# HGRN2's state carried once per 128-token tile instead of twice, with decays counted from the tile's middle

**Profiler page.** One profiled execution on the slowest core, in us unless ns is written; L12 is line 12 of the kernel. 1 busy time (PEld: TensorE's weight loads), 2 busy tenths in 40 slices (PEclk: granted clock), 3 DMA queues, 4 the chain that ended last, 5 costly groups with the idle time before them and its releaser, 6 DMA issues.

```text
span 930.1 us, 18134 instructions; the slowest of 8 cores (924.0 to 930.1 us)
## 1 busy us (share of the span) xinstructions
PE 875.1 (94%) x5986; PEld 520.7 (56%) x5986; DVE 424.8 (46%) x634; ACT 446.0 (48%) x819; POOL 294.9 (32%) x310
## 2 busy tenths in 40 slices
PE   2668999999899999899999999999999999999996
PEld 2336766567666675665456545654455445644762
DVE  3645666676667657422135222432166215621512
ACT  4667777777777765532136312641254124411421
POOL 1202654565444544332015300531045103610210
PEclk9989999999999999899999999999999999999999
DMA  8980799999994019466656994698549965894793
GB/s 252 337 294 24 92 139 127 132 141 114 145 115 76 7 32 327 151 236 231 234 179 229 310 315 150 220 300 307 188 162 317 308 223 184 259 306 160 236 319 122
DMA packets 36845, 186.04 MB, mean 200 GB/s; under 512 B 4498, under 2 KB 6802, under 8 KB 22292
## 3 DMA queue, kind: packets, MB, share of 16 engines
q1 hardware_dynamic: 31876, 166.01, 54.3%
q0 software_dynamic: 4880, 18.88, 17.6%
HBM read 185.92 MB, written 36.70 MB: 239 GB/s over the span
## 4 chain that ended last, share of the span: by engine, by line
PE 83%; DMA 6%; ACT 4%; issue 3%; DVE 2%; POOL 1%; SPq 0%; DVEq 0%; ACTq 0%; POOLq 0%
PE ps L1039 25%; PE ps L1019 25%; PE ps L723 10%; PE ps L733 9%; PE ps L915 5%; DMA wf<-w_in 4%; DMA xt<-x 2%; PE ps L986 1%; ACT win L1466 1%; PE ps L934 1%; PE ps L809 1%; PE ps L729 1%; PE ps L890 1%; PE ps L959 1%; PE ps L744 0%
## 5 line engine op out<-in xcount | busy, mean ns | idle before, releaser
L1039 PE MATMUL ps<-wring,aT 128*128 128x512 bf16 x1088 | 240.1, 379 | 0.0
L1019 PE MATMUL ps<-h2T,wring 128*128 128x384 bf16 (+1 forms) x1488 | 233.7, 317 | 0.0
L694 POOL TENSOR_TENSOR aT<-rl 128x384 bf16<-128x384 f32 (+1 forms) x96 | 83.2, 868 | 366.4 <-ACT rl L1701 365.9
L1019 PEld LDWEIGHTS ps<-h2T,wring 128*128 128x128 bf16 x1488 | 144.3, 98 | 81.5
L1039 PEld LDWEIGHTS ps<-wring,aT 128*128 128x128 bf16 x1088 | 105.9, 98 | 125.2
L1701 ACT ACTIVATE rl<-ps 128x384 f32<-128x384 f32 (+1 forms) x192 | 89.6, 472 | 142.4 <-PE ps L1019 137.7
L733 PE MATMUL ps<-win,ogT 128*128 128x512 bf16 x544 | 132.7, 390 | 9.8 <-ACT win L1466 9.8
L723 PE MATMUL ps<-ogT,win 128*128 128x256 bf16 x1024 | 123.2, 275 | 13.8 <-ACT vph L1518 5.1
L723 PEld LDWEIGHTS ps<-ogT,win 128*128 128x128 bf16 x1024 | 98.1, 98 | 31.8 <-issue 18.1
L1353 DVE TENSOR_TENSOR aT<-rl 128x384 bf16<-128x384 f32 (+1 forms) x96 | 61.1, 640 | 115.4 <-ACT rl L1701 114.7
L733 PEld LDWEIGHTS ps<-win,ogT 128*128 128x128 bf16 x544 | 51.0, 100 | 70.2 <-issue 17.9
(11 more groups left out here) (156 smaller groups left out, 1109.6 us busy)
## 6 DMA issues: line engine op xcount, KB each, us to landing
wring<-wu_s SPq DMA_DIRECT2D x48, 1024.0 KB, 5.9
wring<-wd_s SPq DMA_DIRECT2D x48, 1024.0 KB, 10.7
wf<-w_in SPq DMA_DIRECT2D x16, 1024.0 KB, 12.0
xt<-x SPq DMA_DIRECT2D x17, 512.0 KB, 18.0
Xb<-x SPq DMA_DIRECT2D x17, 512.0 KB, 10.8
y<-Xb SPq DMA_DIRECT2D x17, 512.0 KB, 10.8
wu_s<-w_up POOLq DMA_DIRECT2D x8, 1024.0 KB, 24.2
wd_s<-w_down POOLq DMA_DIRECT2D x8, 1024.0 KB, 44.3
```

What stands on the lines that cost most here:

```text
L694: g.tensor_tensor(out=aT[:, f, 0:n], in0=rl[m % 4][:, 0:n], in1=rl[m % 4][:, 0:n], op=ALU.mult).then_inc(g_aT, 1)
L1019: mm = pe.matmul(ps[bank][:, 0:n], lhsT=wup[w % NR][:, kc, (f % 4) * 128:(f % 4 + 1) * 128], rhs=h2T[:, kc, 0:n], start=kc == 0, stop=kc == 7)
L1039: mm = pe.matmul(ps[2 * l + half], lhsT=aT[:, 4 * q + f, l * 128:(l + 1) * 128], rhs=wdn[w % NR][:, f, half * 512:(half + 1) * 512], start ...
```

**Timings so far.**

- time, median of 3 runs: 931.85 us (931.21 to 1023.76)
- profiled execution: time, span of the slowest core: 931.65 us, 930.1 us
- granted TensorE clock, mean of each core: 0.985 to 0.994 of full speed
- PE busy over the span: 875.1 us (94%)
- from 100 to 380 us, busy: PE 270.51, DVE 186.55, ACT 205.47, POOL 143.81 us of 280
- from 228 to 248 us (mostly a step with even s), busy: PE 19.75, DVE 14.99, ACT 13.61, POOL 10.35 us of 20
- chain that ended last, by engine: PE 83%, DMA 6%, ACT 4%, issue 3%, DVE 2%, POOL 1%

**Task.**

```python
def step(S, inp):                       # one chunk of C = 64 tokens
    qb, kb, vb, gb = inp
    b = jnp.cumsum(gb, axis=2)
    b_last = b[:, :, -1:, :]
    diff = b[:, :, :, None, :] - b[:, :, None, :, :]
    decay = jnp.exp(jnp.where(causal[:, :, None], diff, -jnp.inf))
    A = jnp.einsum('bhtd,bhsd,bhtsd->bhts', qb, kb, decay)
    o = jnp.einsum('bhts,bhsv->bhtv', A, vb) + jnp.einsum('bhtd,bhdv->bhtv', qb * jnp.exp(b), S)
    k_dec = kb * jnp.exp(b_last - b)
    S_new = S * jnp.exp(b_last[:, :, 0, :])[..., None] + jnp.einsum('bhsd,bhsv->bhdv', k_dec, vb)
    return S_new, o
...
o_h, s_hg_new = chunk_gla(hq, 1.0 - f, v_in, jnp.log(f), s_hg)
```

**Modification.**

`update_hg`, `state_hg`, `decayed_hg` and `cast_hg` run once per tile, over 128 tokens. The running sums still restart at token 64; `from_middle` (new, on DVE) copies the two ends of each tile's sums to `lastB` and subtracts the first half's end from the first half, so that all sums count from the tile's middle. The state is held as it is at the middle, so it is decayed by the second half's end times the next tile's first half's end (`stepS`, a product of 128x4 on POOL). The causal mask covers the whole tile. `out_hg` has two matmuls per head instead of three. On ACT `rstd_ret` moves ahead of `exp_f(s)` and `square_hg`; on DVE the second `from_middle` stands behind `values_ret`.

```diff
+            def from_middle(i):
+                if i < 16:
+                    v.wait_ge(v_scan, i + 1)
+                    b3 = B3[i % 2].rearrange("p (h i c t) -> p h i c t", h=2, i=2, c=2)
+                    v.tensor_copy(out=lastB[i % 2], in_=b3[:, :, :, :, 63]).then_inc(v_ends, 1)
+                    v.wait_ge(v_ends, i + 1)
+                    b3 = B3[i % 2].rearrange("p (n c t) -> p n c t", n=4, c=2)[:, :, 0, :]
+                    mid = lastB[i % 2].rearrange("p h i c -> p (h i) c")[:, :, 0]
+                    v.tensor_tensor(out=b3, in0=b3, in1=bc_last(mid, 64), op=ALU.subtract).then_inc(v_mid, 1)
...
             def exp_f(i):
-                a.wait_ge(v_scan, i + 1)
+                a.wait_ge(v_mid if i < 16 else v_scan, i + 1)
...
             # DVE, step s
-                state_hg(j, 0)
+                state_hg(j)
...
                     scan(s)
+                    from_middle(s)
                     rotary(s, 0)
                     kt_qt(s)
                     rotary(s, 1)
...
-                state_hg(j, 1)
                 values_ret(s)
+                if first_half and s < 16:
+                    from_middle(s + 1)
                 gated_hg(j)
...
             # POOL
+                    g.tensor_tensor(out=stepS, in0=lastP[j // 2 % 2][:, :, j % 2, 1],
+                                    in1=lastP[(j + 1) // 2 % 2][:, :, (j + 1) % 2, 0], op=ALU.mult).then_inc(g_step, 1)
...
+                g.tensor_tensor(out=Sh, in0=Sh, in1=bc_last(step, 128), op=ALU.mult).then_inc(g_Sh, 1)
...
             # PE
                 for h in range(4):
-                    mm = pe.matmul(PS4(RU)[:, h, :], lhsT=ktmh[r, h, :], rhs=vph[j % 2][r, h, :], start=True, stop=True)
+                    mm = pe.matmul(PS4(RU)[:, h, :], lhsT=ktmh[:, h, :], rhs=vph[j % 2][:, h, :], start=True, stop=True)
...
                     pe.matmul(PS4(RO)[:, h, :], lhsT=vph[j % 2][:, h, :], rhs=ATh[:, h, :], start=True, stop=False)
-                    pe.matmul(PS4(RO)[:, h, 0:64], lhsT=Sbh[1][:, h, :], rhs=q_of(j, h)[:, 0:64], start=False, stop=False)
-                    mm = pe.matmul(PS4(RO)[:, h, 64:128], lhsT=Sbh[0][:, h, :], rhs=q_of(j, h)[:, 64:128], start=False, stop=True)
+                    mm = pe.matmul(PS4(RO)[:, h, :], lhsT=Sbh[j % 2][:, h, :], rhs=q_of(j, h), start=False, stop=True)
...
                 out_hg(j)
-                update_hg(j, 1)
                 proj(*units[6])
                 sums_hg(j)
...
             # ACT, step s
                 cast_ret(j)
                 if s % 2 == 0:
                     log_f(s)
-                cast_hg(j, 0)
                 if s % 2 == 0 and s < 16:
                     log_f(s + 1)
                 if s + 2 < NT:
                     copy_hT(s + 2)
+                rstd_ret(j)
                 if s % 2 == 0:
                     exp_f(s)
                 square_hg(j)
-                rstd_ret(j)
```

More of the change, by code:

```diff
@@ L180, in build_nc @@
         lastP = [A(f"lastP{k}", [4, 2, 2], F32) for k in range(2)]
+        lastB = [A(f"lastB{k}", [2, 2, 2], F32) for k in range(2)]
+        stepS = A("stepS", [4], F32)
         gateP = [A("gateP0", [4, 2, 128], F32)]
@@ L298, in build_nc @@
         a_Sbr = sem("a_Sbr")
-        p_u1 = sem("p_u1")
-        p_u2 = sem("p_u2")
+        p_u = sem("p_u")
+        v_ends = sem("v_ends")
+        v_mid = sem("v_mid")
+        g_step = sem("g_step")
         v_Sh = sem("v_Sh")
@@ L538, in _ @@
                     sp.dma_start(out=srp.rearrange("h p v -> p h v"), in_=Sr).then_inc(d_st, 16)
-                    sp.wait_ge(g_Sh, 32)
+                    sp.wait_ge(g_Sh, 16)
                     sp.dma_start(out=shp.rearrange("h p v -> p h v"), in_=Sh).then_inc(d_st, 16)
@@ L576, in _ @@
             g.memset(ones, 1.0).then_inc(g_init, 1)
-            g.memset(Sbh[1], 0.0).then_inc(g_init, 1)
+            g.memset(Sbh[0], 0.0).then_inc(g_init, 1)
             g.memset(scanm, 1.0).then_inc(g_scanm, 1)
@@ L613, in decayed_ret, with decayed_hg @@
                 g.tensor_tensor(out=Sr, in0=Sr, in1=bc_last(gtab[:, 0, 1, :], 128), op=ALU.mult).then_inc(g_Sr, 1)
[L615 to L618, removed]
+            def decayed_hg(j):
+                if j < 15:
+                    g.wait_ge(a_e1, (j + 1) // 2 * 2 + 2)
+                    if j >= 1:
+                        g.wait_ge(g_Sh, j)
+                    g.tensor_tensor(out=stepS, in0=lastP[j // 2 % 2][:, :, j % 2, 1],
+                                    in1=lastP[(j + 1) // 2 % 2][:, :, (j + 1) % 2, 0], op=ALU.mult).then_inc(g_step, 1)
+                    g.wait_ge(g_step, j + 1)
+                g.wait_ge(v_Sh, j + 1)
+                step = stepS if j < 15 else lastP[1][:, :, 1, 1]
+                g.tensor_tensor(out=Sh, in0=Sh, in1=bc_last(step, 128), op=ALU.mult).then_inc(g_Sh, 1)
             def normed_ret(j):
@@ L643, in _ @@
                 decayed_ret(j)
-                decayed_hg(j, 0)
+                decayed_hg(j)
                 if s < NT:
@@ L649, in _ @@
                     rotated_k(s)
-                decayed_hg(j, 1)
                 normed_hg(j)
@@ L783, in update_ret @@
                 if j >= 1:
-                    pe.wait_ge(v_Sh, 2 * j)
+                    pe.wait_ge(v_Sh, j)
                 for h in range(4):
@@ L798, in out_ret, with update_hg @@
                 mm.then_inc(p_or, 1)
[L800 to L807, removed]
+            def update_hg(j):
+                pe.wait_ge(v_ktmh, j + 1)
+                pe.wait_ge(a_vph, j + 1)
+                pe.wait_ge(v_Sr, j + 1)
                 for h in range(4):
-                    mm = pe.matmul(PS4(RU)[:, h, :], lhsT=ktmh[r, h, :], rhs=vph[j % 2][r, h, :], start=True, stop=True)
-                mm.then_inc((p_u1, p_u2)[c], 1)
+                    mm = pe.matmul(PS4(RU)[:, h, :], lhsT=ktmh[:, h, :], rhs=vph[j % 2][:, h, :], start=True, stop=True)
+                mm.then_inc(p_u, 1)
             def out_hg(j):
@@ L814, in out_hg @@
                 pe.wait_ge(v_t1r, j + 1)
-                pe.wait_ge(a_Sbh, 2 * j + 1)
+                if j >= 1:
+                    pe.wait_ge(a_Sbh, j)
                 for h in range(4):
                     pe.matmul(PS4(RO)[:, h, :], lhsT=vph[j % 2][:, h, :], rhs=ATh[:, h, :], start=True, stop=False)
-                    pe.matmul(PS4(RO)[:, h, 0:64], lhsT=Sbh[1][:, h, :], rhs=q_of(j, h)[:, 0:64], start=False, stop=False)
-                    mm = pe.matmul(PS4(RO)[:, h, 64:128], lhsT=Sbh[0][:, h, :], rhs=q_of(j, h)[:, 64:128], start=False, stop=True)
+                    mm = pe.matmul(PS4(RO)[:, h, :], lhsT=Sbh[j % 2][:, h, :], rhs=q_of(j, h), start=False, stop=True)
                 mm.then_inc(p_oh, 1)
@@ L859, in _ @@
                 out_ret(j)
-                update_hg(j, 0)
+                update_hg(j)
                 proj(*units[4])
@@ L1064, in _ @@
             out_ret(15)
-            update_hg(15, 0)
+            update_hg(15)
             first_out_proj(2, 0)
@@ L1070, in _ @@
             out_hg(15)
-            update_hg(15, 1)
             h2_transposes(0, 1)
@@ L1086, in _ @@
             up_begin(5, 0, 256)
-            pe.wait_ge(v_Sh, 32)
+            pe.wait_ge(v_Sh, 16)
             for f in range(EARLY):
@@ L1129, in copy_ktmh @@
                 if j >= 1:
-                    v.wait_ge(p_u2, j)
+                    v.wait_ge(p_u, j)
                 v.tensor_copy(out=ktmh, in_=PST(T1)[:, 0:4, :]).then_inc(v_ktmh, 1)
@@ L1151, in state_ret, with state_hg @@
                 v.tensor_tensor(out=Sr, in0=Sr, in1=PS4(RU), op=ALU.add).then_inc(v_Sr, 1)
[L1153 to L1158, removed]
+            def state_hg(j):
+                v.wait_ge(p_u, j + 1)
+                if j >= 1:
+                    v.wait_ge(g_Sh, j)
+                    v.wait_ge(a_Sbh, j)
                 v.tensor_tensor(out=Sh, in0=Sh, in1=PS4(RU), op=ALU.subtract).then_inc(v_Sh, 1)
@@ L1243, in _ @@
             scan(0)
+            from_middle(0)
             rotary(0, 0)
             scan(1)
+            from_middle(1)
             cast_win(8)
@@ L1390, in _ @@
             residual(0, 1)
-            state_hg(15, 0)
+            state_hg(15)
             gated_ret(15)
             normed_residual(0, 1)
-            state_hg(15, 1)
             residual(0, 2)
@@ L1501, in exp_f @@
             def exp_f(i):
-                a.wait_ge(v_scan, i + 1)
+                a.wait_ge(v_mid if i < 16 else v_scan, i + 1)
                 if i < 16:
                     if i >= 4:
-                        a.wait_ge(g_Sh, 4 * (i // 2) - 4)
-                    ends = B3[i % 2].rearrange("p (h i c t) -> p h i c t", h=2, i=2, c=2)[:, :, :, :, 63]
-                    a.activation(out=lastP[i // 2 % 2][:, 2 * (i % 2):2 * (i % 2) + 2, :, :], in_=ends, func=AF.Exp)
+                        a.wait_ge(g_Sh, i // 2 * 2 - 2)
+                    a.activation(out=lastP[i // 2 % 2][:, 2 * (i % 2):2 * (i % 2) + 2, :, :], in_=lastB[i % 2], func=AF.Exp)
```

(16 more changed lines are left out.)

**Effect.** The edit cost 1.7% of the run time.

The changed kernel takes 948.72 us (median; 947.27 to 950.78) against 933.36 us of the kernel before, timed beside it: a ratio of 1.0174, 95% interval 1.0138 to 1.0210. It is slower by 1.74%, some 16 us. Some executions of either kernel ran much longer, with a lower granted clock on one die (1077.08 us at 0.82 to 0.84 for one of the kernel before); the ratios leave them out. The profiled execution has a span of 947.7 us; the mean granted clock of the cores is 0.985 to 0.993, as before.

A forecast was written before the change was run, and what follows sets the result against it. PE, nearly always at work in the mixer steps, was taken as the bound. Odd steps minus 3 us, even steps minus 3 to plus 4, waits perhaps 1 or 2 shorter: minus 3 us, 929 us, range 921 to 936.

The forecast's parts named there:

- The saving on PE: Mixer steps: each tile loses the second state update's four matmuls, 0.33 to 0.4 us; sixteen tiles give 5.3 to 6.4 us at most.
- The four waits for the values: PE's waits for ACT's copy of the values, 5.1 us in four places, perhaps shortened by 1 or 2 us.
- DVE's longer chain in even steps: DVE in even steps loses a 0.68 us state add, gains two subtractions at 0.7 us per pair: about 0.7 us more.
- the price of the products: DVE's products in even steps: ACT's exponentials before them start perhaps 1 us later; no change of the products' durations was counted.
- the hiding of DVE's lateness: Scores come about 1 us later in three or four even steps; elsewhere PE's wait for the values hides it.
- Odd steps were to keep their 0.4 us: Odd steps, with DVE idle, keep PE's saving of 0.4 us each: minus 3 us in all.
- The counter-case: Every even step loses 1.7 us on DVE's longer chain, nothing hides it: plus 13.6 less 6.4, about 939 us.

**Why the prediction was wrong.**

The forecast was 929 us, a slight gain; the kernel became 1.74% slower, outside the range.

Length of a step of PE in the profiled executions, from the start of its qk transposes to the next, in us (mean of the six even and six odd steps from step 4 on, median of the eight cores; the even steps of a kernel agree within 0.1 us on all cores):

| kernel | even steps | odd steps | ratio to the kernel before |
|---|---|---|---|
| before | 18.83 | 19.29 | |
| changed | 20.83 | 19.65 | 1.0174 |
| changed, order on ACT put back | 19.61 | 19.52 | 1.0049 |
| changed, subtraction left out | 20.19 | 18.20 | 1.0014 |
| changed, both | 18.85 | 18.97 | 0.9969 |
| changed, POOL's product moved behind the keys' rotation | 19.76 | 19.46 | 1.0072 |

**The main cause.** An even step takes 2.0 us more on every core, which in eight even steps is the whole loss. The largest part of it is an overlap. The logarithm of the retention sums stands ahead of the exponentials now, so POOL gets its normalizer early; the subtraction and the new order hold DVE's two products of the even step back. So POOL's product for `ogT` now lies on the second of these products, which takes 1.75 us in place of 0.68, while POOL's rotation of the queries lengthens the first (1.23 us) as it had lengthened the second before (1.22 us). The two take 2.83 us instead of 1.75, at a place where DVE was already the last to arrive. With only POOL's product moved behind the keys' rotation, and everything on ACT and DVE left as changed, an even step is 1.07 us shorter and the ratio to the kernel before falls from 1.0174 to 1.0072, so the overlap is 1.02% of the 1.74%.

**The rest of the loss.** With POOL's product moved, an even step is still 0.93 us longer than in the kernel before; the products still begin 0.91 us later after the running sum there (4.15 against 3.24 us), as the exponentials before them are late. That this delay is the remainder is read from the two numbers; no run takes it away alone. In even steps the subtraction costs 0.76 us with the order put back, the new order 1.34 us without the subtraction, and both together 1.98 us, so they nearly add up. In the whole time they do not (0.80% and 0.45%, together 2.05%), because of the odd steps, where the new order without the subtraction is 0.77 us faster than neither; why is not shown.

**The saving on PE.** The prediction counted the four matmuls of the second state update, 0.33 us and a gap per tile, 5.3 to 6.4 us in all, and nothing for the output matmuls. In the trace the update is really gone (the last output matmul starts at 211.30 and the next unit at 211.36), and the output matmuls take 0.46 us instead of 0.56 (210.90 to 211.36, 239.28 to 239.84). But with the subtraction left out and the order put back, the kernel is only 0.31% faster, and an even step as long as in the kernel before (18.85 and 18.83 us). So even steps were not bound by PE alone: PE lost about 0.26 us in them at the sums of the HGRN output and 0.30 us at the PSUM bank that the keys' rotation frees, though its list of waits hardly showed either, and what PE saved there became longer waits at the same two places (4.1 and 3.2 us in all). The four waits for the values, 5.1 us before, each come behind a wait of ACT for the transfer of an input tile (0.59 to 2.25 us on ACT, 0.52 to 2.19 us on PE); with both undone ACT still waits 6.2 us for these transfers and PE 7.1 us for the values.

**DVE's longer chain in even steps.** The prediction named the right chain, from the sums over the products to `copy_qkT` and the scores, and sized the subtraction at 0.7 us per pair and the delay of the products at 1 us. The first pair takes 0.62 us (211.12 to 211.74, where the next operation starts), the products begin 0.92 us later after the sum: both as forecast, near enough. The second pair takes 1.17 us, as its copy of 8 elements took 0.73 instead of 0.17 us beside POOL's rotation of the keys.

**The steps that failed** are two. The first is the price of the products: the prediction shifted them in time and put the change of their durations at nothing without a reason, though in the kernel before the second of them took 1.22 us where the first, of equal size, took 0.69, and did not ask what POOL would be doing at the new time. That missed 1.1 us in each even step. The second is the hiding of DVE's lateness: even without the overlap the kernel takes 939.33 us, still outside the range, because the lateness reached PE in every even step and not in three or four. (The terms of the prediction's sum come to minus 4 us at their middle, not minus 3; that changes nothing.)

**The second failed step: scores about 1 us later, in three or four even steps.** This is wrong twice. PE waited for the late engines not only at the scores (0.59 us) but at the sums (1.26) and at the bank that the keys' rotation frees (1.59); step 4, from one start of the qk transposes to the next, went from 18.83 to 20.83 us on the slowest core. And all later even steps up to step 14 take 20.82 or 20.83 us as well. The `copy_qkT` at 248.05, on which the prediction's reading rested, stands at the start of an odd step; the chain that makes it late is the even step's.

**Odd steps were to keep their 0.4 us, and the four waits for the values to shrink.** The waits grew to 8.3 us in seven places, and an odd step takes 19.65 us instead of 19.29. ACT idles 3.58 us for the second subtraction, then makes the second tile's exponentials, loads its table and only then copies the values: 1.09 us of PE at the start of an odd step, on top of the wait at the scores. With the subtraction left out the waits for the values fall to 5.2 us in four places and PE's wait at the scores goes.

**The counter-case** (every even step loses 1.7 us on DVE's chain, 939 us) had the direction and the chain. It fell short because the chain grew by 2.3 us, and because the 6.4 us of saving set against it did not shorten the steps.

**What to carry to other kernels.**

When work moves in time, price it at its new neighbours, not at its old duration: before moving an operation of VectorE, look in the timeline for what GpSimd will be doing then, and for rows of the same operation with two durations. Making an engine off the critical path earlier can cost as much as making it later, as POOL's normalizer did here. If two edits are each meant to help the other, time all four combinations and compare them step by step: here the two costs nearly add up in even steps, and the total time hides it. A list of waits can miss short ones; before counting on an engine that is 94% busy, compare the same unit of work in several places (here 1.72, 1.98 and 2.02 us).

**What the runs showed of the hardware.**

DVE's products with both inputs in SBUF did not share with POOL, they waited for it. In five traces the product that overlaps an operation of POOL ends about 0.55 us after that operation's end, nearly its whole undisturbed time (0.69 us in the row, 0.60 from one start to the next): in the changed kernel POOL ends at 214.64 and 216.31 and the two products at 215.19 and 216.86, without the subtraction 207.63 and 208.18, and in the kernel before 242.48 and 243.03. The wait goes both ways: POOL's product took 1.72 us instead of 1.27 where DVE's first product was still running as it began. The rotation, with one input in PSUM, kept 0.68 us (211.03) beside POOL's product in the run with the order put back.

The Trainium skill, "SBUF — State Buffer", section "Who interferes with whom", says that a VectorE instruction with two SBUF inputs contends with a GpSimd instruction that reads SBUF, that the order of issue decides which of the two is blocked, and that one with at most one SBUF input outside the two-port modes does not contend. The rows above agree on all three points, with 1.75 against 0.68 us for the same product. It also names copies among the operations that can take the shared ports, where their operands allow it. The copy of 8 elements took 0.73 us beside POOL's rotation (219.70) and 0.17 us with POOL idle (211.12), which agrees; but with POOL's product moved it took 0.15 us at 212.38 beside a rotation that began at 212.35, and there the subtraction behind it took 0.77 us instead of 0.42, so not every overlap of a copy costs it time.
